# One block for the whole kernel, four engines joining at a counter, column groups for the modulation products

### What is the reference?

```python
def first_block(x, ...):
    for l in range(2):
        h = rms_norm(x, attn_norm_g[l])
        pa, pb, pc = split_sizes(h @ w_in[l], (1056, 768, 448))
        ya, yb, yc = rwkv7_mixer(pa, ...), dilated_mixer(pb, ...), mla_mixer(pc, ...)
        x = x + jnp.concatenate([ya, yb, yc], axis=-1) @ w_out[l]
        h = rms_norm(x, ffn_norm_g[l])
        x = x + (jax.nn.silu(h @ ffn_w_gate[l]) * (h @ ffn_w_up[l])) @ ffn_w_down[l]   # 2816 wide
    return rms_norm(x, final_norm_g)

def second_block(x, c, ctx, c_ctx, ...):
    xc = ctx
    for i in range(2):
        mod = jax.nn.silu(c) @ ada_w[i] + ada_b[i]          # 1024 -> 6 * 1024
        modc = jax.nn.silu(c_ctx) @ ada_w[i] + ada_b[i]     # the same weights, a second row
        ...                                                 # norm, attention, residual, norm
        x = x + g2 * peer_ffn(h2, ...)
        if i == 0:
            xc = xc + cg2 * peer_ffn(h2c, ...)

def peer_block(hb, w_q, sub_keys, u_tab, v_tab):            # per token 8 heads x 16 experts of 16384
    ...                                                     # two top-16 searches give expert, g
    u = u_tab[expert]                                       # 128 rows of 1024 floats per token
    act = jax.nn.gelu(jnp.einsum('nhkd,nd->nhk', u, hb))
    return jnp.einsum('nhk,nhkd->nd', g * act, v_tab[expert])
```

### Which lines change?

All stages lie in one program block. At the end of a stage TensorE, ScalarE, VectorE and SyncE each drain, add one to a counter and wait until it has reached four times the number of stages; SyncE then clears the stage's semaphores in one instruction. Two sets of semaphores alternate. GpSimd takes no part: it fetches all rows of the context in one loop, held only by the ring. The reuse of a weight slot is signalled by the products' own semaphores, so TensorE no longer waits for its own last product of a group and counts it. The modulation products (two rows out of 1024 inputs) run in four column groups of 32, each with two of the eight input tiles, and are summed afterwards. The shares of rows per stage change, and the weights of the experts' sum are worked out in the output stage instead of inside feed forward. Some buffers are shared differently (the entry ring of the second block lends two of its ten places from the context's ring).

```diff
 @contextmanager
-def stage(nc, names, buffers=()):
+def stage(m, names, buffers=()):
...
-        with nc.Block() as block:
-            yield block, s, b
-        for n in names.split():
-            nc.sync.sem_clear(s[n])
-        nc.all_engine_barrier()
+        yield m.block, s, b
+        m.stages += 1
+
+        def join(eng):
+            eng.drain().then_inc(m.joined, 1)
+            eng.wait_ge(m.joined, JOINING * m.stages)
...
+        @m.block.sync
+        def _(sp):
+            join(sp)
+            sp.sem_clear(range(first, first + len(names)))
...
         for g in range(self.started, min(g1, len(self.sizes))):
-            if g >= WSLOTS:
-                eng.wait_ge(self.mem.w_used, g - WSLOTS + 1)
+            if done and g - WSLOTS >= g0:
+                eng.wait_ge(*done(g - WSLOTS - g0))
...
                 ins.then_inc(s.prod_done, 1)
-                if j % 4 == 3:
-                    pe.wait_ge(s.prod_done, j + 1)
-                    pe.sem_inc(m.w_used, 1)
...
-    SHARE = dict(in_projection=26, rwkv=70, latent_heads=4, attention=14, out_projection=12, feed_forward=106)
+    SHARE = dict(in_projection=32, rwkv=72, latent_heads=8, attention=16, out_projection=12, feed_forward=92)
+    TAIL_SHARE = dict(project_qkv=12, attention=14, out_projection=12, peer_queries=10)
...
+    def fetch(self, pool):
 
         m = self.m
-        first, end = self.until[name]
-        self.end_of_stage = end
-        for r in range(first, end):
-            if self.before + r >= CTX_RING:
-                pool.wait_ge(m.ctx_used, self.before + r - CTX_RING + 1)
+        pool.wait_ge(m.joined, JOINING * m.stages)
+        for r, (blk, v, k) in enumerate(self.order):
+            if r >= CTX_RING:
+                pool.wait_ge(m.ctx_used, r - CTX_RING + 1)
             pool.indirect_dma_start(
...
-                rows.take(v, 3 if j >= U_TILES else min(3, SLOTS - rows.taken))
+                rows.take(v, 4, "feed_forward")
...
+def column_group_products(pe, m, bank, w, k0, k1):
+
+
+    for k in range(k0, k1):
+        for q in range(COLUMN_GROUPS):
+            ins = pe.matmul(m.ps[GROUP * q:GROUP * (q + 1), bank, :], m.silu[:, 2 * q + k, :], w[:, 2 * q + k, :],
+                            start=(k == 0), stop=(k == 1), skip_group_check=True)
+    return ins
...
-                    for k in range(KT):
-                        ins = pe.matmul(m.ps[0:2, g % 2, :], m.silu[:, k, :], w[:, k, :], start=(k == 0), stop=(k == KT - 1))
+                    ins = column_group_products(pe, m, g % 2, w, 0, 2)
                     ins.then_inc(s.prod_done, 1)
-                    pe.wait_ge(s.prod_done, g + 1)
-                    pe.sem_inc(m.w_used, 1)
```

More of the change, by code:

```diff
@@ L148, in chain, with _ @@
     return link
+STAGE_SEMS = 46
+JOINING = 4
 @contextmanager
-def stage(nc, names, buffers=()):
+def stage(m, names, buffers=()):
+    nc, own, names = m.nc, m.nc.next_id(), names.split()
+    first = m.sem_first[m.stages % 2]
+    assert len(names) <= STAGE_SEMS
     with ExitStack() as ctx:
-        own = nc.next_id()
-        s = Names({n: ctx.enter_context(nc.semaphore(f"{n}_{own}")) for n in names.split()})
+        s = Names({n: nc.alloc_semaphore(f"{n}_{own}", num=first + i) for i, n in enumerate(names)})
         b = Names({n: ctx.enter_context(nc.sbuf_tensor(f"{n}_{own}", shape, dt)) for n, shape, dt in buffers})
-        with nc.Block() as block:
-            yield block, s, b
-        for n in names.split():
-            nc.sync.sem_clear(s[n])
-        nc.all_engine_barrier()
+        yield m.block, s, b
[3 more added lines that the diff above has]
+            eng.wait_ge(m.joined, JOINING * m.stages)
+        @m.block.tensor
+        def _(pe):
+            join(pe)
+        @m.block.scalar
+        def _(act):
+            join(act)
+        @m.block.vector
+        def _(v):
+            join(v)
+        @m.block.sync
+        def _(sp):
+            join(sp)
+            sp.sem_clear(range(first, first + len(names)))
+        for n in names:
+            nc.release_semaphore(s[n])
 class WeightRing:
@@ L368, in in_projection @@
 def in_projection(nc, m, d, ring, l, rows):
-    with stage(nc, NORM_SEMS + " loras prod_done evacuated mixed step_v h_in",
+    with stage(m, NORM_SEMS + " loras prod_done evacuated mixed step_v h_in",
                norm_buffers(SEQ) + [("pad", [P, A_TILES, SEQ + 1], F32)]) as (block, s, b):
@@ L376, in in_projection @@
                  (3, 0, 512), (3, 0, 512), (3, 256, 512), (3, 384, 512), (4, 0, 256), (4, 128, 256)]
+        last_tile = [1 + max(j for j, tile in enumerate(tiles) if tile[0] == g) for g in range(G_MOD - G_IN)]
         dest = [b.pad[:, j, 1:SEQ + 1] for j in range(A_TILES)]
@@ L388, in _ @@
             sp.dma_start(m.lora[:, :, :], d.lora[l]).then_inc(s.loras, 16)
[L389 to L393, removed]
+            ring.load_to(sp, g0 + G_MOD + WSLOTS, g0 + G_IN, lambda n: (s.prod_done, last_tile[n]))
         @block.tensor
@@ L439, in _ @@
                                        in1=b.pad[:, j, 1:SEQ + 1], op0=ALU.mult, op1=ALU.add).then_inc(s.mixed, 1)
-                rows.take(v, 3)
+                rows.take(v, 3, "in_projection")
             rows.take_rest(v, "in_projection")
@@ L457, in rwkv @@
             "grow_done state_ready y_done y_copied mean_done centered var_done var_root act_tanh mod_done mod_copied mod_kept0 mod_kept1")
-    with stage(nc, sems, bufs) as (block, s, b):
+    with stage(m, sems, bufs) as (block, s, b):
         b.update(bv=b.sig, v0=b.kk, v1=b.k2, sa0=b.sig, sa1=b.ic, y=b.cum, p_prev=b.yc, th=b.yc, sg=b.r0, at=b.inv, ct=b.ms,
@@ L497, in mod_part @@
                 w = view(KT, 512)(ring.slot(g0 + G_MOD + n))
[L498 to L501, removed]
+                ins = column_group_products(pe, m, mod_bank(n), w, k0, k1)
+                if k1 == 2:
                     ins.then_inc(s.mod_done, 1)
-                    pe.wait_ge(s.mod_done, n + 1)
-                    pe.sem_inc(m.w_used, 1)
             pe.wait_ge(s.acted, 3)
@@ L675, in _ @@
             link(v.memset(b.state[:, 0, :, :], 0.0))
-            rows.take(v, 4)
+            rows.take(v, 4, "rwkv")
             v.wait_ge(s.acted, 5)
@@ L691, in _ @@
             v.sem_inc(s.ready_bonus, 1)
-            rows.take(v, 3)
+            rows.take(v, 3, "rwkv")
             v.wait_ge(s.kk_root, 1)
@@ L708, in _ @@
             v.sem_inc(s.scaled, 1)
-            rows.take(v, 6)
+            rows.take(v, 6, "rwkv")
             v.wait_ge(s.bonus_sum, 1)
@@ L726, in _ @@
                     keep(2, b.mkt, "before", 6)
-                rows.take(v, 6 if lev else 2)
+                rows.take(v, 6 if lev else 2, "rwkv")
                 if lev == 0:
@@ L739, in _ @@
                 t, q = c // 2, c % 2
-                rows.take(v, 4 if c else 2)
+                rows.take(v, 4 if c else 2, "rwkv")
                 v.wait_ge(s.sa_done, c + 1)
@@ L760, in _ @@
                          s.y_copied)
-            rows.take(v, 2)
+            rows.take(v, 2, "rwkv")
             v.wait_ge(s.mean_done, 1)
@@ L920, in _ @@
         def _(sp):
[L921 to L925, removed]
+            ring.load_to(sp, g0 + G_OUT + WSLOTS, g0 + G_UQ, lambda n: (s.prod_done, (3, 7)[n]))
         @block.tensor
@@ L1015, in _ @@
             wide = lambda i: m.ps[:, i, :].rearrange("p (f t) -> p f t", f=2)
-            rows.take(v, 3)
+            rows.take(v, 3, "latent_heads")
             v.wait_ge(s.rope_done, 3)
@@ L1031, in first_attention @@
 def first_attention(nc, m, d, b2, rows):
-    with stage(nc, ATT_SEMS, attention_buffers(SEQ)) as (block, s, b):
+    with stage(m, ATT_SEMS, attention_buffers(SEQ)) as (block, s, b):
         units = []
@@ L1047, in first_attention @@
                                   m.mix[:, 4 + h, q], hide=m.masks("causal_hide", t)))
[L1048 to L1052, removed]
+        tensor, scalar, vector = attention(m, s, b, units, lambda v: rows.take(v, 1, "attention"))
         @block.tensor
@@ L1065, in _, with out_projection @@
             rows.take_rest(v, "attention")
-def out_projection(nc, m, ring, group, src, dst, gate, rows=None):
-    with stage(nc, "prod_done added squared summed root", [("sq", [P, KT, SEQ], F32)]) as (block, s, b):
+def out_projection(nc, m, ring, group, src, dst, gate, rows=None, weigh_rows=False):
+    with stage(m, "prod_done added squared summed root step_w tanh_in tanh_out", [("sq", [P, KT, SEQ], F32), ("th", [P, SLOTS], F32)]) as (block, s, b):
         @block.sync
         def _(sp):
[L1073 to L1078, removed]
+            ring.load_to(sp, group + NG_O + WSLOTS, group, lambda n: (s.prod_done, 4 * (n + 1)))
         @block.tensor
@@ L1112, in _ @@
         def _(v):
+            if weigh_rows:
+                rows.weigh(v, chain(v, s.step_w), s, b.th[:, :])
             for j in range(KT):
@@ L1121, in _ @@
                 if rows:
-                    rows.take(v, 2)
+                    rows.take(v, 2, "out_projection")
```

(73 more changed lines are left out.)

240 lines of the change are left out of this document (80 added, 160 removed).

### Where does the old version spend its time?

One profiled execution on the slowest core, in us unless ns is written; L12 is line 12 of the kernel. 1 busy time (PEld: TensorE's weight loads), 2 busy tenths in 40 slices (PEclk: granted clock), 3 DMA queues, 4 the chain that ended last, 5 costly groups with the idle time before them and its releaser, 6 DMA issues. The chain is left out here.

```text
span 3618.8 us, 31432 instructions
## 1 busy us (share of the span) xinstructions
PE 2789.4 (77%) x10098; PEld 1781.8 (49%) x10098; DVE 2228.3 (62%) x5250; ACT 581.0 (16%) x1595; POOL 1162.5 (32%) x1028
## 2 busy tenths in 40 slices
PE   8894768689957867998688587777779857787776
PEld 1573646478846466887457232322236733332222
DVE  0339676655556757555677687665546377766555
ACT  0221120210002102000131111111113211111111
POOL 0000344234443532344231344444410014444442
PEclk9997877789979968999799799999989979899999
DMA  8422677569978755899454799999952239999997
GB/s 321 150 72 95 229 269 243 178 212 354 348 259 311 272 171 191 325 342 357 150 176 144 319 418 420 421 420 421 421 213 70 72 153 420 421 421 421 421 418 309
DMA packets 208228, 1026.34 MB, mean 284 GB/s; under 512 B 23240, under 2 KB 24488, under 8 KB 141760
## 3 DMA queue, kind: packets, MB, share of 16 engines
q0 software_dynamic: 147456, 805.37, 57.0%
q1 hardware_dynamic: 59744, 214.69, 16.4%
q10 hardware_dynamic: 864, 4.28, 0.3%
HBM read 1020.53 MB, written 3.72 MB: 283 GB/s over the span
## 5 line engine op out<-in xcount | busy, mean ns | idle before, releaser
L2146 PE MATMUL ps<-w_ring,diag 128*128 128x512 f32 x1216 | 578.8, 623 | 171.4 <-ACT diag L2109 171.1
L1255 POOL DMA_INDIRECT ctx_ring<-in_peer_u,ctx_expert x256 | 305.5, 1193 | 891.6 <-POOLq L162 514.0
L2029 DVE SCALAR_TENSOR_TENSOR w_ring<-w_ring,htok 128x1024 f32<-128x1024 f32 x304 | 371.9, 1224 | 237.8 <-DMA w_ring<-in_peer_uv,expert 237.3
L2146 PEld LDWEIGHTS ps<-w_ring,diag 128*128 128x128 f32 x1216 | 228.3, 196 | 517.7 <-ACT diag L2109 276.7
L2146 PE MATMUL ps<-own,diag 128*128 128x512 f32 x624 | 313.5, 644 | 205.2 <-ACT diag L2109 205.2
L2016 POOL DMA_INDIRECT w_ring<-in_peer_uv,expert x304 | 333.1, 1096 | 408.2 <-PE ps L2146 396.7
L1267 DVE SCALAR_TENSOR_TENSOR ctx_ring<-ctx_ring,h_now 128x1024 f32<-128x1024 f32 x256 | 306.6, 1224 | 125.3 <-DMA ctx_ring<-in_peer_u,ctx_expert 116.8
L2016 POOL DMA_INDIRECT own<-in_peer_uv,expert x156 | 166.6, 1068 | 637.8 <-POOLq L162 367.8
L1255 POOL DMA_INDIRECT ctx_ring<-in_peer_v,ctx_expert x208 | 249.0, 1197 | 284.8 <-DVE sum L1271 120.6
L1173 PE MATMUL ps<-mix,w_ring 128*128 128x256 f32 x1408 | 313.1, 384 | 14.0 <-DVE mix L360 8.2
L2146 PEld LDWEIGHTS ps<-own,diag 128*128 128x128 f32 x624 | 118.1, 201 | 394.5 <-ACT diag L2109 278.5
(11 more groups left out here) (395 smaller groups left out, 4110.7 us busy)
## 6 DMA issues: line engine op xcount, KB each, us to landing
w_ring<-in_weights SPq DMA_DIRECT2D x392, 512.0 KB
w_ring<-in_peer_uv,expert POOLq DMA_INDIRECT x304, 15.8
ctx_ring<-in_peer_u,ctx_expert POOLq DMA_INDIRECT x256
ctx_ring<-in_peer_v,ctx_expert POOLq DMA_INDIRECT x208
own<-in_peer_uv,expert POOLq DMA_INDIRECT x156, 15.8
consts_sb<-in_consts ACTq DMA_DIRECT2D x1, 1867.0 KB, 9.9
cT_first<-in_ctx_by_feature ACTq DMA_DIRECT2D x1, 1024.0 KB
xT<-in_x_by_feature ACTq DMA_DIRECT2D x1, 1024.0 KB
```

The lines of the kernel that those rows point to most:

```text
L1255: pool.indirect_dma_start(out=m.ctx_ring[:, r % CTX_RING, :], out_offset=None, in_=expert_tables(self.d)[r // SLOTS], in_offset=bass.Indir ...
L2029: v.scalar_tensor_tensor(out=u, in0=u, scalar=1.0, in1=m.htok[:, blk, :], op0=ALU.mult, op1=ALU.mult, accum_out=b.dots[:, e:e + 1]).then_i ...
L2146: ins = pe.matmul(m.ps[:, 2 * blk + half, :], b.diag[:, e % DIAGS, :], entry(e)[:, D + half * 512:D + (half + 1) * 512], start=(k == 0), s ...
```

### What were the times without the change?

| what | us |
| --- | --- |
| median of 3 runs | 3609.58 (3601.81 to 3609.76) |
| profiled execution | 3620.59 |
| its span | 3618.8 |
| TensorE busy (matmul) | 2789.4 (77%) |
| VectorE busy | 2228.3 (62%) |
| GpSimd busy | 1162.5 (32%) |
| ScalarE busy | 581.0 (16%) |

### Did it help?

New time over old: 0.9853, so faster.

| what | before | after |
| --- | --- | --- |
| median, us | 3609.67 | 3556.47 |
| ratio to the kernel before (95% interval) | 1 | 0.9853 (0.9834 to 0.9872) |
| span of the profiled execution, us | 3618.8 | 3554.7 |
| TensorE busy, us | 2789.4 | 2688.1 |
| VectorE busy, us | 2228.3 | 2229.3 |

The kernel is 53 us (1.5%) faster, about half of the 108 forecast. One of the four executions of the kernel after took 14415 us, four times the others; nothing on record explains it, and the ratio leaves it out.

A forecast was written before the change was run, and what follows sets the result against it. The first 2300 us were taken as short stages held mostly by TensorE, some by DMA, with the gather stages unchanged. Gains 45 + 28 + 12 + 20 + 8 = 113 us, 5 perhaps given back: 3502 us, range 3445 to 3565.

The forecast's parts named there:

- Stage ends: 28 boundaries between the short stages: 2.7 us seen at one, about 1 us left with a counter, 1.6 us each, 45 us.
- the dropped wait of TensorE: Feed forward: TensorE no longer waits for its own product at each weight group, a gain of 8 us.
- Modulation: Modulation stage: four overlapping column groups need about 2 us a weight group, loads set the pace, 28 us go.
- rwkv: rwkv stage: the same column-group products, partly hidden behind rows on VectorE, give 12 us for both layers.
- Feed forward: Feed forward: four rows a tile spread the 40 rows crowding the DMA-held down products, 10 us a layer, 20 in all.
- the starving: Feed forward, part of the slower case: four rows a tile beside the weights starve the gate products, 12 us a layer.
- the way to the other side: Whole kernel: column groups run serially, boundaries hardly shrink, gate products starve; 3635 us, chance of slower 0.05.
- Moved rows: latent_heads: rows moved into this stage may give 5 us of the gain back.

### Why was the prediction half right?

The forecast was 3502 us, 108 us less than before; the kernel took 3556.5, 53 us less. From kernel to kernel the runs measured these steps (ratios to the kernel before, of 3610 us). With the four engines meeting at a counter, one loop that fetches the rows and weight slots freed by the products' own counts, but with the shares of rows and the modulation products put back, the kernel took 51 us less (0.9858; 36 to 66 us). The column groups, added to that, took 25 more (0.979). The new shares of rows with four rows a tile in feed forward then gave back 23 (0.9853). Such steps add up to the 53 us by construction; in the other order the rows cost 26 and the column groups gave 28 (0.9931 with the new shares and one column group).

The main cause of the gain is the shorter stage end. The stretches at stage ends in which TensorE, ScalarE and VectorE all stand idle came to 61 us before and to 29 with the counter, a median of 1.46 and of 0.30 us: 32 of the 51 us. The other 19 lie inside the stages and are not told apart. The main cause of what is missing is four rows a tile: with three, and all else as in the change, the kernel took 3528.8 us, 28 less (0.9773, 0.9721 to 0.9826).

- Stage ends and the dropped wait of TensorE were forecast at 45 and 8 us, 53 in all, and the kernel with only these (and the fetching loop) took 51 us less. The sum is right, in part by luck. The 45 us took one end with 2.7 us for all 28 and left about 1 us there, for which no row stood. Only six of 27 ends were longer than 2.7 us before, and 0.30 us was left at the median: the ends gave 32 us. The 8 us of the dropped wait were not measured by themselves.
- Modulation was forecast to give 28 us, paced by loads. The stage gave 28, and DMA runs there at its full share at 406 GB/s. The column groups made 24 of it (104.1 us without them, 79.7 with them), the rest came with the counter. The pace was right; that the number fits is in part luck, for the forecast had 29 MB at 372 GB/s and the stage moved 32 MB at 406. The column groups overlap: 16 passes took 1.92 us against 7.03, both at a granted clock of 1.00. The Trainium skill's "TensorEngine Tiling (Array Packing)", section "Tiling Modes", says that different tiles load weights and multiply in parallel; the trace agrees, at 7.03 / 1.92 = 3.7 times.
- rwkv was forecast to give 12 us by the column groups. They gave 8 over both layers with 70 rows there and nothing with 72, where the stage took 203.1 and 199.7 us with one group and 204.1 and 202.0 with four. With one group the two added rows cost nothing (202.8 and 199.4 us with 70), with four groups 5 and 6 us a layer. Why is not shown, and 4 us is what equal stages differ by between these kernels.
- Feed forward was forecast to give 20 us because four rows a tile spread the transfers. This step failed, in its sign. With three a tile and all else as in the change the kernel took 3528.8 us, 28 less than with four, and the two feed forwards 23 less. The prediction had counted bytes and TensorE's pace, but not that the product of gate and up stands behind the rows on VectorE: a row that has not landed (5.87 us in one place) holds that product, and with it the bank that TensorE needs. TensorE's idle time before gate and up products was 48.8 us with four a tile, 41.5 of it ended by that product, and 7.2 with three. With four rows a tile of half the bytes and the same work on VectorE, in a single execution, that product ended 15.1 us, so most of the wait was for rows to land. That feed forward became shorter all the same, by 32 us, comes from its 14 rows fewer, for which the sum had no term: with three a tile they are worth 30 and 24 us. The prediction had named the starving, at 12 us a layer, but only as the way to the other side; it measured 13 and 10.
- Moved rows were forecast to cost 5 us, in latent_heads; what in_projection, rwkv and attention took more was put at nothing, without a reason. This step failed too. The moved rows cost 10 us a layer in latent_heads, 14 and 15 in in_projection, 5 and 6 in rwkv and nothing in attention (three a tile, new shares against old), which is all that feed forward won by losing them. In in_projection TensorE was done 12 us before the last row, with DMA at its full share. With rows of half the size that stage was 8 and 13 us shorter. In latent_heads four rows more took 4.6 us of VectorE's own time, and the fifth row of the last five was late by another 5.4: the ring of four holds four rows ahead, so its fetch began only when the first of them was used, at 661.8 us, and ended 8.5 us later. A row fetched earlier in the stage, with no weights in flight, took 5.0. The Trainium skill's "DMA: Bandwidth & Descriptors", section "Issuing engines are not separate DMA queues", says that transfers started by different engines run on the same 16 DMA engines and interleave. The trace agrees: from 667 to 670 us GpSimd's rows and SyncE's weights had about half of 418 GB/s each.

In the sum the rows were forecast at 15 us of gain and cost 23: 38 of the 55 us that are missing. The rest is the column groups, 25 instead of 40, and the stage ends with the dropped wait, 51 instead of 53.

### What carries over to other kernels?

What a background transfer costs depends on the stage that takes it. Two more rows cost nothing in attention, where the two lengths with 14 and with 16 rows agree within 1 us. Where the rows were the last thing that the stage waited for, and shared DMA with weights, they cost about 2.5 us each (in_projection, latent_heads), about what feed forward won for each row that it lost (2 us). So look for a stage that has something else to wait for until its end, and count how many rows the ring holds ahead: a ring of four covered four. Before raising how many of them an engine takes between two pieces of main work, look at what stands behind them on that engine: here one late row delayed the product that another engine waited for. A stage end at which four engines meet at one counter left 0.3 us of idle time, so many short stages can be joined that way.

### What did the runs show that was not expected?

Halving the bytes of a late row hardly brought it earlier: in latent_heads VectorE waited 5.38 us for the full row and 4.70 for half of it, and the stage shrank by only 1.3 us. And the sum of moving 14 rows a layer to four other stages was zero within the runs (3528.8 against 3529.7 us), although feed forward shrank by 30 and 24 us and three of the four grew by 5 to 15.
